# New order tables and PSUM banks for the last two periods of a window encoder

**Profiler page.** One profiled execution on the slowest core, in us unless ns is written; L12 is line 12 of the kernel. 1 busy time (PEld: TensorE's weight loads), 2 busy tenths in 40 slices (PEclk: granted clock), 3 DMA queues, 4 the chain that ended last, 5 costly groups with the idle time before them and its releaser, 6 DMA issues.

```text
span 1211.7 us, 28610 instructions; the slowest of 8 cores (1205.2 to 1212.2 us)
## 1 busy us (share of the span) xinstructions
PE 1131.5 (93%) x9407; PEld 551.7 (46%) x9548; DVE 856.1 (71%) x1610; ACT 688.8 (57%) x1029; POOL 276.5 (23%) x410
## 2 busy tenths in 40 slices
PE   2899999999999999999999999999999999999875
PEld 1544444444444444444444444444444445444432
DVE  4544867779586776958677695867769586776786
ACT  3436555756565575746557564654757465474662
POOL 4101221212222122222212222221322212132234
PEclk9999999999999999999999999999999999999997
DMA  9982325243343524244352424435243343513504
GB/s 213 205 149 89 92 105 144 106 142 81 149 107 125 144 105 141 73 151 108 130 144 105 145 77 147 101 132 145 105 136 79 140 109 130 154 36 121 162 2 173
DMA packets 61487, 148.60 MB, mean 123 GB/s; under 512 B 7456, under 2 KB 40480, under 8 KB 59168
## 3 DMA queue, kind: packets, MB, share of 16 engines
q1 hardware_dynamic: 58752, 138.75, 37.6%
q0 software_dynamic: 2016, 7.87, 4.0%
q10 hardware_dynamic: 576, 0.15, 0.1%
HBM read 85.66 MB, written 33.55 MB: 98 GB/s over the span
## 4 chain that ended last, share of the span: by engine, by line
PE 71%; DVE 9%; issue 8%; DMA 5%; ACT 4%; POOL 1%; DVEq 0%; ACTq 0%; POOLq 0%; SPq 0%
PE ps L431 15%; PE ps L442 15%; PE ps L576 15%; PE ps L543 7%; PE ps L493 7%; PE ps L512 4%; PE ps L523 3%; DMA sb_XT<-xT 3%; DMA sb_Wp<-w_in 2%; PE ps L484 2%; DVE sb_XTOK L955 1%; ACT sb_PT L680 1%; PE ps L532 1%; PE ps L449 1%; DVE sb_PT L847 1%
## 5 line engine op out<-in xcount | busy, mean ns | idle before, releaser
L431 PE MATMUL ps<-sb_XN,sb_Wp 128*128 128x512 bf16 x1117 | 264.2, 379 | 6.7 <-ACT sb_YY L712 3.6
L680 ACT ACTIVATE sb_PT<-ps 128x1024 bf16<-128x1024 f32 x188 | 191.5, 1022 | 70.2 <-PE ps L512 70.0
L442 PE MATMUL ps<-sb_XN,sb_Wp 128*128 128x512 bf16 (+1 forms) x1008 | 227.8, 373 | 3.3 <-issue 1.9
L431 PEld LDWEIGHTS ps<-sb_XN,sb_Wp 128*128 128x128 bf16 x1152 | 106.0, 98 | 134.7 <-issue 21.0
L1024 POOL TENSOR_TENSOR sb_MA<-sb_TO,sb_SGA 128x256 bf16<-128x256 f32 x128 | 92.1, 720 | 298.8 <-DVE sb_TO L861 294.7
L847 DVE TENSOR_TENSOR sb_PT<-sb_PT,sb_ET 128x1024 bf16<-128x1024 bf16 x192 | 141.4, 763 | 24.5 <-ACT sb_PT L680 24.4
L730 ACT ACTIVATE sb_TH<-sb_XTOK 128x1024 bf16<-128x1024 f32 x60 | 63.3, 1055 | 164.0 <-DVE sb_XTOK L955 130.0
L962 DVE SCALAR_TENSOR_TENSOR sb_XTOK<-sb_XTOK,sb_SS,sb_fgb 128x1024 f32<-128x1024 f32 x60 | 89.8, 1497 | 80.1 <-POOL sb_SS L1033 80.1
L442 PEld LDWEIGHTS ps<-sb_XN,sb_Wp 128*128 128x128 bf16 x1024 | 95.4, 98 | 110.9 <-issue 9.0
L576 PE MATMUL ps<-sb_Wo,sb_MTC 128*128 128x512 bf16 x498 | 128.9, 380 | 0.7
L576 PE MATMUL ps<-sb_Wo,sb_MTA 128*128 128x512 bf16 x480 | 125.6, 381 | 3.5 <-DVE sb_XT L955 0.9
(11 more groups left out here) (99 smaller groups left out, 1431.5 us busy)
## 6 DMA issues: line engine op xcount, KB each, us to landing
sb_R<-sb_HB SPq DMA_DIRECT2D x256, 135.0 KB, 3.3
sb_XT<-xT SPq DMA_DIRECT2D x15, 2048.0 KB, 9.1
sb_XTOK<-xtok SPq DMA_DIRECT2D x60, 512.0 KB, 3.4
y<-sb_XTOK SPq DMA_DIRECT2D x60, 512.0 KB, 2.7
sb_Wp<-w_in POOLq DMA_DIRECT2D x9, 512.0 KB, 28.2
sb_XT<-xT SPq DMA_DIRECT2D x4, 512.0 KB, 9.0
sb_R<-xT SPq DMA_DIRECT2D x1, 2048.0 KB, 17.0
sb_Wo<-w_out POOLq DMA_DIRECT2D x4, 512.0 KB, 24.9
```

The costliest lines, as they stand in the source:

```text
L431: m = t.matmul(P, lhsT=weight(kc, c0, 128), rhs=xn_of(stage[1], kc, x0, 512), start=(kc == 0), stop=(kc == KC - 1))
L442: m = t.matmul(out, lhsT=weight(kc, c0, 128), rhs=x, start=(kc == 0), stop=(kc == KC - 1))
L680: a.activation(out=PT[:, i % 2, kb, :, :], in_=PSA[:, b:b + 2, :], func=AF.Exp, scale=0.125, bias=kbias[:, kcol:kcol + 1] if edge else 0.0 ...
```

**Starting point.**

| | before |
|---|---|
| median of 3 timed runs | 1219.58 us (1214.46 to 1386.16) |
| the profiled execution's own time | 1214.4 us |
| its span, slowest core | 1212.2 us |
| spans of the eight cores | 1205.2 to 1212.2 us |
| TensorE matmul busy, whole span | 1131.5 us (93%) |
| VectorE busy | 856.1 us (71%) |
| ScalarE busy | 688.8 us (57%) |
| GpSimd busy | 276.5 us (23%) |
| mean granted TensorE clock | 0.992 |

**Reference program.**

```
h = rms_norm(x, norm_g);  proj = h @ w_in        # 1024 -> 2816
q, k, v, g_attn, u_conv, g_conv = split(proj)
attn = windowed_gqa(q, k, v, sink)               # |t-s| <= 128, ALiBi, sink logit, 128-query blocks
conv = silu(layer_norm(depthwise31(val * sigmoid(gate)) + dw_b))
mix  = concat(attn * silu(g_attn), conv * silu(g_conv))
y    = rms_norm(x + mix @ w_out, final_g)
```

**Change tried.** The five LAST tables are rewritten. No stage is added or dropped, and no other line differs. Among the moves: sc00 goes ahead of three gc projections, ex00 ahead of the gct; gc and the first score and convolution stages take other banks; mu31 goes ahead of the td, mu32 stands behind y3 alone, td, pd21, y and od3 are interleaved anew; tr1 and tr2 go behind oa3; sc32 goes behind pv20; the last oa take banks 0, 4, 2, 6.

```diff
--- before.py
+++ after.py
@@ -80,26 +80,26 @@
 
 
 PE_LAST = """
-    gc0-1@4 gc1-1@0 gc2-1@1 gc3-1@4 sc00@6 sc01@2 sc02@0 cv0@4 cv1@2 pv00@5 sc10@6 sc11@0 sb0@4
-    cv2@3 sb1 sc12@6 pv01@5 cv3@2 sc20@6 pv10@5 sc21@0 sb2 sc22@6 pv11@5 sb3 sc30@2 sc31@0 tr0@5
-    sc32@6 oa0@2 oa1@0 ob0 ob1 tr1@5 oa2@2 pv20@5 lnr@4 ob2 pv21@5 lnm@0 oa3@2 tr2@5 ob3 pv30@5
-    oa0+1@0 pv31@5 oa1+1@2 ob0+1 tr3@5 ob1+1 oa2+1@0 oa3+1@2 ob2+1 ob3+1
+    gc0-1@7 gc1-1@6 sc00@2 gc2-1@5 gc3-1@4 sc01@2 sc02@0 sc10@6 cv0@5 cv1@2 sc11@0 pv00@6 cv2@3
+    sb0@4 sc12@0 cv3@5 sb1 sc20@0 pv01@2 pv10@6 sc21@2 sc22@6 sb2 pv11@5 sc30@2 sc31@0 sb3 tr0@6
+    oa0@2 oa1@0 ob0 ob1 oa2@2 pv20@4 sc32@6 ob2 pv21@0 lnm@4 lnr@5 oa3@2 tr1@7 tr2@7 ob3 pv30@6
+    oa0+1@0 pv31@3 oa1+1@4 ob0+1 ob1+1 tr3@7 oa2+1@2 oa3+1@6 ob2+1 ob3+1
 """
 ACT_LAST = """
-    gct0-1 gct1-1 gct2-1 gct3-1 ex00 ex01 ex02 ya0 yb0 ya1 ex10 yb1 ex11 ya2 ex12 yb2 ya3 ex20 yb3
-    ex21 ex22 ex30 ex31 ex32 mt0 oq0 mt1 oq1 oq2 ta0 mt2 ta1 ta2 ta3 oq3 mt3 oq0+1 oq1+1 oq2+1 oq3+1
+    ex00 gct0-1 gct1-1 gct2-1 gct3-1 ex01 ex02 ya0 ex10 yb0 ex11 ya1 yb1 ya2 ex12 yb2 ya3 ex20 yb3
+    ex21 ex22 ex30 ex31 oq0 mt0 ex32 oq1 oq2 mt1 ta0 ta1 ta2 ta3 mt2 oq3 oq0+1 mt3 oq1+1 oq2+1 oq3+1
 """
 DVE_LAST = """
-    gcd0-1 gcd1-1 gcd2-1 gcd3-1 mu00 mu01 mu02 pd00 mu10 mu11 pd01 mu12 pd10 mu20 pd11 va mu21 vb
-    mu22 vc od0 vd od1 pd20 mu30 od2 pd21 td0 td1 td2 td3 y0 y1 y2 od3 y3 mu31 mu32 of0 pd30 of1
-    pd31 of2 of3 od0+1 od1+1 of0+1 of1+1 od2+1 od3+1 of2+1 of3+1
+    gcd0-1 gcd1-1 gcd2-1 gcd3-1 mu00 mu01 mu02 pd00 mu10 mu11 mu12 pd01 pd10 mu20 va mu21 mu22 vb
+    mu30 vc pd11 od0 vd od1 pd20 mu31 od2 td0 td1 pd21 td2 y0 y1 td3 od3 y2 y3 mu32 of0 of1 pd30 of2
+    pd31 of3 od0+1 od1+1 of0+1 of1+1 od2+1 od3+1 of2+1 of3+1
 """
 POOL_LAST = """
-    yp0 yp1 ma00 yp2 ma01 yp3 ma10 ma11 op0 ma20 op1 ma21 op2 z0 z1 z2 z3 op3 ma30 ma31 op0+1 op1+1
+    yp0 yp1 yp2 ma00 ma01 yp3 op0 ma10 ma11 op1 ma20 ma21 op2 z0 z1 z2 z3 op3 ma30 ma31 op0+1 op1+1
     op2+1 op3+1
 """
 SP_LAST = """
-    xl0 xl1 xl2 xl3 xl0+1 xl1+1 st0 st1 xl2+1 xl3+1 st2 st3 st0+1 st1+1 st2+1 st3+1
+    xl0 xl1 xl2 xl3 xl0+1 xl1+1 st0 st1 st2 xl2+1 st3 xl3+1 st0+1 st1+1 st2+1 st3+1
 """
 
 WINDOW_STAGES = ("sc", "ex", "mu", "pv", "pd", "ma", "tr", "mt", "cv", "ya", "yb", "yp", "sb", "lnr", "lnm",
```

**Predicted.** TensorE was taken to bound the last periods until the last window's layer norm, then VectorE. Gains of 1.5 + 1.0 + 1.0 = 3.5 us, from a level between 1214.4 and 1219.6 us, gave 1214.0 us, range 1208 to 1221.

**Effect.** Change in run time: -0.17%.

After takes 1214.03 us (median of 22 runs, 1211.52 to 1217.18), before 1216.7 us (22 runs beside it). The ratio is 0.9983, with a 95% interval of 0.9976 to 0.9990: 2.1 us faster (1.2 to 2.9), 0.17%. The first three runs of before, which the prediction had, have a median of 1219.58 us. The ratios leave out disturbed runs, in which one die is slower, while the medians keep them; four of the 22 of before were such (1292 to 1408 us).

A forecast was written before the change was run, and what follows sets the result against it.

The forecast's parts named there:

- Bounds: Last periods: TensorE sets the pace until the last window's layer norm, then VectorE, busy 10.79 of 11 us.
- The head: Start of the end: new banks remove two 1.0 us TensorE waits; about 1 us of 2 reaches the statistics.
- The layer norm's end: VectorE behind last y: one mask product saves 1.1 of 2.24 us; last projection about 2.5 us earlier altogether.
- The clock: TensorE's 10.2 us hole, cut in two, gives back about 1 of 2.3 us lost to the lower clock.
- The other side: Strongest counter-case: od2, pd11, mu31 before td0, late exponentials; td 3 us later, end about 1221 us; no separate chance.

The follow-up runs named there:

- one bank alone: Before with one bank number changed, gc1 in bank 6 and not 0, nothing moved; ratio to before 0.9993 (0.9982 to 1.0003).

**Why the prediction was right, and where it was wrong.**

The prediction was 1214.0 us and the measured median is 1214.03. The hit to 0.03 us is luck. The expected gain was 3.5 us, the measured gain is 2.1 us (1.2 to 2.9). Taken from the level then known, 3.5 us less than 1219.6 us would have been 1216.1, and less than the profiled execution's 1214.4 it would have been 1210.9; the number named lies between. Before's own median then fell to 1216.7 us in more runs. The parts of the sum were placed wrongly too: one came out larger than said, one came to nothing in the new order, and one had the wrong sign.

**Main cause of the outcome.** The kernel got faster because two bank waits of TensorE at the start of the last stretch are gone. Before, the second gate projection waited 1.0 us for PSUM bank 0, which VectorE's last layer norm subtraction still read, and the first convolution waited 1.0 us for bank 4, which the last gate still read. With four bank numbers changed in the old tables and nothing moved, the first convolution starts 2.2 us earlier, the last statistics 1.9 us, the last projection 1.95 us, and the last VectorE operation ends 1.4 us earlier, more than the 1.0 us of the whole change (means of eight cores). With the new first stages alone the ratio to before is 0.9976; with all the rest new and the first stages old it is 1.0001 (0.9989 to 1.0012). So the gain sits in the first stages; the rewritten remainder of the five tables is worth nothing that can be measured.

**Bounds.** Said: TensorE sets the pace until the last layer norm, then VectorE. The first half is right: with the two waits gone and the old order kept, 1.9 of the 1.9 us at the convolution reach the first layer norm product. The second half holds for before. In after the last projection waits for GpSimd's z, which wait for an output projection that TensorE runs at half clock, so TensorE is back on the path.

**The head.** Said: the two 1.0 us waits go, but ScalarE lets only about 1 us of the 2 through. The waits went; the damping was the mis-sized term. 1.92 us of 1.93 reach the last statistics with the new first stages on the old rest. In after's own order the last statistics come only 0.4 us earlier than before. They stand behind two more score stages there, and two score stages wait for VectorE's division to release banks, 1.04 and 0.44 us on the slowest core. The output projections behind start as early as on the old rest within 0.1 us (22.95 us against 22.89), and the first layer norm product comes no later in the mean (36.15 us against 36.36; 38.28 before). But on three of the eight cores of after the granted clock fell to 0.50 around these waits, and there the first layer norm product starts at 36.4 to 36.7 us, on the other five at 35.9.

**The layer norm's end.** Said: one mask product behind the last y, not two, saves 1.1 us of 2.24, and with an earlier start of the layer norm (0.6 us) the last projection comes 2.5 us forward. The two named parts add to 1.7 us, not 2.5. Measured: the first layer norm product starts 2.1 us earlier and the last projection 1.4. This step failed: the saving behind the first layer norm product was to be 1.1 us and is none. From there to the end of the last mask product VectorE needs 13.24 us before and 13.48 us after. The 1.1 us was half of 2.24, but the two products were never alike: the first held VectorE for 0.60 us, the second took 1.64 us beside a z of GpSimd, before as well as after. So what left the stretch was 0.60 us, and about 1 us more because only one y is slowed by a z in after (1.65 us) and two were before (1.65 and 1.62 us). What came in was not in the sum: the division pd21, 0.95 us, which stood ahead of the first layer norm product before, a wait of 0.43 us for ScalarE in front of the second y, and about 0.3 us at od3, 0.2 of them a wait for an output projection (slowest cores). Behind it the last projection waits 0.4 us for the z, which now end 1.0 us behind the mask product. With the mask product put back behind the last y the last projection starts 0.6 us later in the mean, and 1.0 us later on the six cores whose clock fell as in after. So the move itself does what was said of it, nearly in full; its company in the new order takes it back.

**The clock.** Said: the hole of 10.2 us cut in two gives back 1 us of clock. This step failed, and its sign was wrong. The second hole, 2.5 us in which a transpose waits for the moved division, stands in front of the last half of an output projection, and on all eight cores of after that half runs for the most part at the lower clock, 0.50. The last residual addition (od3) and the first z wait for it. What it costs shows where the new rest stands behind the old first stages, since there the clock fell on four cores and stayed full on four, behind the same 2.5 us wait. Where it stayed full, VectorE needs 12.36 us from the first layer norm product to the end of the last mask product, 0.88 less than before, and the last projection starts at 51.75 us, 0.65 us earlier than before. Where it had fallen, the projection half ends 1.6 us later or more, VectorE needs 13.5 to 13.6 us, and the last projection starts 1.2 us later or more. So the cut hole did not give 1 us back: where the two kinds of cores can be compared it cost 1.2 us at the last projection. Why the clock fell on some cores and not on others is open. With the transpose moved behind that half, the half ran at the full clock on all eight cores and the z started 2.4 us earlier, but then a z slowed the second y to 1.65 us, VectorE needed 13.30 us, and nothing was won at the last projection (50.94 us against 51.01).

From the last projection's start on, the split changed nothing that can be told: TensorE needs 15.97 us before and 16.33 after, and where the single hole of 10.2 us was kept, 16.50 with the new first stages and 16.28 with four bank numbers; cores of one kernel lie as far apart. Before, the granted clock was 0.50, TensorE's lower level of 1.2 GHz, between 1186.0 and 1190.5 us, right behind the hole. The Trainium skill, page TensorE: Matmul & The Clock Gate, section What's actually happening, describes two states, 1.2 and 2.4 GHz, set by how busy the array was; the trace agrees in that each half-speed piece of this stretch lies behind waits of TensorE.

**The other side.** Said: td may start 3 us later if od2, pd11 and mu31 pile up. It did not: td started 2.1 us earlier in the stretch, and mu31 in that place moved it by 0.1 us.

**Still open.** The stretch accounts for 1.0 us of the 2.1 us (1.2 to 2.9), and for 1.2 us of the first stages' 2.9 us (1.8 to 4.0). No change acts ahead of the stretch, and the start of it varies over 6 us and more between cores of one kernel, so one traced execution of each kernel can't say where the surplus lies. It is not an accident of the slowest core alone: averaged over the spans of all eight cores in the runs that the ratios use, the new first stages take 2.0 us off (10 runs against 29 of before), and four bank numbers alone 1.3 us (11 against 17), where the stretch shows 1.2 and 1.4. Whether sc00 ahead of two of the gates adds anything is open for the same reason: the traces say no, while the timed ratios, 0.9976 with it and 0.9990 without, come from different chips and their intervals overlap.

**What to carry to other kernels.**

Give each stage a PSUM bank whose last reader is long done before you move any work: in the traced stretch four bank numbers brought more (1.4 us) than a rewrite of five tables (1.0 us). The timed runs can't rank the two. Change all stages that share the bank together, since one bank alone passed 0.4 us of its 1.0 us on to the next shared bank. When a row gives one time for two instructions, look at each before you call half of it saved: 2.24 us were 0.60 and 1.64. And when work is moved out of one engine's last stretch, look at what moves in with it, and at which matmuls stand behind each new wait of TensorE: a wait of 2.5 us was followed by half clock on the one projection that two other engines waited for.

**What the runs showed that was not expected.**

VectorE's y (L947, two SBUF inputs) takes 0.69 us with GpSimd idle and 1.65 us beside a GpSimd z; the mask product takes 0.68 us and 1.64 us. GpSimd's z takes 1.16 us in the middle windows and 5.92 us for the four in a row beside them, 1.48 us each. The layer norm product that reads PSUM (L935) is not touched: 0.68 us beside a z. The Trainium skill, page GPSIMD Engine Reference, section 1. Specifications, says GpSimd's SBUF interfaces are shared with VectorE, with contention for VectorE instructions with two SBUF inputs; the trace agrees.

Cores of one run come out in two kinds. With the new rest alone the last mask product ends at 50.4 us on four cores and at 51.6 to 52.3 us on the other four, and with mu31 put back at 49.8 us on two cores and at 50.9 us or later on six. On all sixteen cores the kind goes with the granted clock: where it had fallen to 0.50 before the last half of the output projection ob3 ended, that half ends 1.5 us late or more, the z come late and in one row, and the last mask product is late; where it had not, none of this happens.
